# Splitting feed-forward weights by whole 2048-column slots instead of half slots

## What was changed

Outside of the mixing stages and of the six slots of seven products, a slot of a feed-forward from its seventh half on is copied by one ScalarE instruction of 2048 columns and subtracted by one VectorE instruction of 2048 columns. Both are issued at the even half's place in the order; at the odd half's place nothing is done. ScalarE now waits until TensorE has finished half n-3, n being the even half. The signals rise by 2, at the end of the whole instruction.

```diff
+def whole_slot(h):
+
+    return any(up + 6 <= h < up + 4 * UB + FT - 2 for up in UPS)
@@ ScalarE, split(l, h)
+                if whole_slot(h) and n > 7:
+                    if n % 2 == 0:
+                        act.wait_ge(raw_full[s], (n // 2 // RAW + 1) * 32)
+                        act.wait_ge(half_done, n - RING + 2)
+                        A(w_hi[:, n % RING:n % RING + 2, :].rearrange("p s m -> p (s m)"), raw[:, s, :],
+                          ACT.Copy).then_inc(hi_done, 2)
+                    return
@@ VectorE, split(l, h)
+                if whole_slot(h) and n > 7:
+                    if n % 2 == 0:
+                        dve.wait_ge(hi_done, n + 2)
+                        TT(w_lo[:, n % RING:n % RING + 2, :].rearrange("p s m -> p (s m)"), raw[:, s, :],
+                           w_hi[:, n % RING:n % RING + 2, :].rearrange("p s m -> p (s m)").bitcast(F32),
+                           ALU.subtract).then_inc(lo_done, 2)
+                    return
```

## The computation

```python
def rmsnorm(x, g):
    return x * lax.rsqrt(jnp.mean(x * x, axis=-1, keepdims=True) + EPS) * g

def swiglu(h, w_in, w_out):
    gu = h @ w_in
    g, u = gu[..., :D_FF], gu[..., D_FF:]
    return (jax.nn.silu(g) * u) @ w_out

for l in range(DEPTH):
    x = x + 0.5 * swiglu(rmsnorm(x, norm_ffn1[l]), ffn1_w_in[l], ffn1_w_out[l])
    z = rmsnorm(x, norm_mix[l]) @ mix_w_in[l]
    ...
    x = x + y @ mix_w_out[l]
    x = x + 0.5 * swiglu(rmsnorm(x, norm_ffn2[l]), ffn2_w_in[l], ffn2_w_out[l])
return rmsnorm(x, norm_final)
```

## Where the time went without the edit

| | |
|---|---|
| time, median of 3 | 907.9 us (907.88 to 907.93) |
| profiled execution's own time | 907.8 us |
| its span | 906.1 us |
| PE busy | 897.4 us, 99% |
| DVE busy | 620.3 us, 68% |
| ACT busy | 507.4 us, 56% |
| TensorE's own waits for others | 2.7 us in all |
| DMA, mean | 193 GB/s |
| granted TensorE clock | 0.999 |

### One profiled run, no edit

How to read it: one execution, slowest core, us unless ns; L and a number is a source line. 1 busy time by engine, 2 the same in 40 slices (tenths; PEclk the granted TensorE clock), 3 DMA queues, 4 the chain that set the end, 5 groups by cost and what they waited for, 6 DMA issues and landing times.

```text
span 906.1 us, 12882 instructions
## 1 busy us (share of the span) xinstructions
PE 897.4 (99%) x4935; PEld 743.1 (82%) x4935; DVE 620.3 (68%) x729; ACT 507.4 (56%) x741; POOL 371.8 (41%) x574
## 2 busy tenths in 40 slices
PE   9999999999999999999999999999999999999997
PEld 7888888888878888887888888888888888888886
DVE  5555665458976578868965656653888855789597
ACT  6544454458766456646464445445677654656474
POOL 3488999894510000000055889988734100000000
PEclk9999999999999999999999999999999999999999
DMA  9786555544256677684559665555344476785751
GB/s 281 196 271 188 186 184 180 175 160 142 94 194 200 196 251 230 229 283 159 186 175 246 186 188 186 186 186 186 120 160 143 139 221 196 263 270 188 267 175 46
DMA packets 138381, 174.60 MB, mean 193 GB/s; under 512 B 18760, under 2 KB 110032, under 8 KB 138320
## 3 DMA queue, kind: packets, MB, share of 16 engines
q1 hardware_dynamic: 138032, 173.24, 59.7%
q10 hardware_dynamic: 288, 0.53, 0.2%
HBM read 172.70 MB, written 1.05 MB: 192 GB/s over the span
## 4 chain that ended last, share of the span: by engine, by line
PE 95%; DVE 3%; issue 1%; DMA 1%; ACT 1%; SPq 0%; ACTq 0%; DVEq 0%
PE bank L501 29%; PE bank L503 29%; PE bank L502 29%; PE bank L606 2%; DVE w_lo L1319 1%; PE bank L511 1%; PE bank L833 1%; DVE s_lo L1348 1%; DMA raw<-in_ffn_w_in 1%; PE bank L861 0%; PE bank L851 0%; PE bank L874 0%; PE bank L716 0%; ACT w_hi L1007 0%; PE bank L937 0%
## 5 line engine op out<-in xcount | busy, mean ns | idle before, releaser
L1324 DVE TENSOR_TENSOR w_lo<-raw,w_hi 128x1024 fp32r<-128x1024 f32 x278 | 351.0, 1271 | 214.4 <-ACT w_hi L1016 214.2
L1016 ACT ACTIVATE w_hi<-raw 128x1024 fp32r<-128x1024 f32 x278 | 292.7, 1061 | 242.0 <-PE bank L503 223.2
L501 PE MATMUL bank<-w_hi,x_hi 128*128 128x512 f32 x856 | 336.5, 393 | 0.0
L503 PE MATMUL bank<-w_hi,x_lo 128*128 128x512 f32 x856 | 333.5, 390 | 0.0
L502 PE MATMUL bank<-w_lo,x_hi 128*128 128x512 f32 x856 | 333.2, 389 | 0.0
L501 PEld LDWEIGHTS bank<-w_hi,x_hi 128*128 128x128 f32 x856 | 160.7, 188 | 35.2 <-issue 2.5
L503 PEld LDWEIGHTS bank<-w_hi,x_lo 128*128 128x128 f32 x856 | 160.7, 188 | 33.7
L502 PEld LDWEIGHTS bank<-w_lo,x_hi 128*128 128x128 f32 x856 | 160.8, 188 | 32.3
L1664 POOL TENSOR_TENSOR rstd_c<-ms_c,neg_half 128x2 f32<-128x2 f32 (+1 forms) x7 | 7.7, 1106 | 394.9 <-DVE ms_c L1367 394.9
L501 PE MATMUL bank<-w_hi,h_hi 128*128 128x512 f32 (+1 forms) x283 | 111.0, 392 | 0.0
L503 PE MATMUL bank<-w_hi,h_lo 128*128 128x512 f32 (+1 forms) x283 | 109.7, 387 | 0.0
(11 more groups left out here) (231 smaller groups left out, 886.9 us busy)
## 6 DMA issues: line engine op xcount, KB each, us to landing
raw<-in_ffn_w_in SPq DMA_DIRECT2D x172, 512.0 KB
raw<-in_ffn_w_out SPq DMA_DIRECT2D x32, 1024.0 KB
raw<-in_mix_w_in SPq DMA_DIRECT2D x12, 1024.0 KB
raw<-in_mix_w_out SPq DMA_DIRECT2D x8, 1024.0 KB
sums_b<-in_ffn_w_out SPq DMA_DIRECT2D x16, 512.0 KB, 6.9
raw<-in_ffn_w_out SPq DMA_DIRECT2D x12, 512.0 KB
area<-in_ffn_w_out SPq DMA_DIRECT2D x8, 512.0 KB, 6.4
raw<-in_ffn_w_out SPq DMA_DIRECT2D x12, 256.0 KB
```

The source lines that it names most:

```text
L501: mm(o, hi_a, hi_b, start=first, stop=False)
L503: return mm(o, lo_a, hi_b, start=False, stop=last)
L1016: A(w_hi[:, n % RING, :], raw[:, s, (n % 2) * 1024:(n % 2) * 1024 + 1024], ACT.Copy).then_inc(hi_done, 1)
L1324: TT(w_lo[:, n % RING, :], raw[:, s, (n % 2) * 1024:(n % 2) * 1024 + 1024], w_hi[:, n % RING, :].bitcast(F32), ALU.subtract).then_inc(lo_d ...
```

## On the chip

Slower: a run takes 1.4% more time than it did.

The changed kernel takes 921.17 us (median of 4 runs, 919.97 to 922.30) against 907.91 us before: ratio 1.0144, interval 1.0129 to 1.0159, so 13.3 us slower.

What follows compares the result with a forecast made beforehand. TensorE, busy 897.4 of 906.1 us, was taken to bound the kernel. To 908 us the prediction added 8.4 us of late slots (4.2 in each layer) and 0.7 by estimate, forecasting 917.0 us, range 911.5 to 922.

Steps and rivals of the forecast that it cites:

- Nothing to gain from cheaper splits: Whole kernel: TensorE waits for others only 2.7 us, so cheaper copies and subtractions can gain next to nothing.
- No loss where VectorE has room: First feed-forwards and most of the others: 1.1 us of slack is left after the later, longer split; nothing is lost.
- The waits: Up projection of the second feed-forwards, where VectorE is full: late slots cost some 4.2 us per layer, 8.4 in both.
- 3.3 us at slot 42: Second feed-forward's up projection: VectorE's queue reaches slot 42 at 391.4 and ends it at 393.7, 3.3 us late.
- 0.9 us at slots 26 and 30: Same up projection, earlier sums: these slots should cost about another 0.9 us in the same way.
- The queue: VectorE from slot 36, released at 366.88 and split at 371.1: 20.3 us of work before slot 42, ended at 393.7.
- 0.7 for stretched subtractions and a sum's split: Estimated 0.7 us where VectorE's subtractions are stretched or a sum's split stands before a slot.
- The picture of one full queue: Second feed-forwards' up projection: VectorE, working almost without a pause, makes slots late, some 4.2 us in each layer.

## Review

### Why the prediction was right, and what it left out

The main cause of the 13.3 us: a whole slot (two halves, 2048 columns of weights) is released for its copy one half later and is ready at best 4.2 us after its release (copy 1.92, subtraction 2.29 us), where TensorE needs it after about 5.4 us (24 matmuls, 0.2265 us apart); in the up projection of each layer's second feed-forward, VectorE and ScalarE have more other work in their queues than that slack, so TensorE waits 8.6 us in six waits, which with what those waits bring after them make up the loss. That the loss lies only there is shown by one run: with slots 26 to 42 of that projection split by halves again and all other slots whole, the kernel took 908.76 us, beside 908.25 us before on the same chip.

**Nothing to gain from cheaper splits: right.** VectorE and ScalarE work 18 and 19 us less, and the 85 slots left whole in that run gained nothing: TensorE was busy 99% of the time before.

**No loss where VectorE has room: right.** The first feed-forwards and the down projections showed no wait for a whole slot, though the subtractions are slower in places there (up to 2.85 us, against 2.29). The slack covers that: from the start of slot 36's copy to the end of its subtraction the trace has 4.31 us (368.57 to 372.88), 1.1 us less than 5.4, as the prediction had it.

**The waits: right in sum.** The prediction had 4.2 us in each layer, the trace has 0.77 + 1.41 + 2.15 = 4.33. It placed 3.3 us at slot 42 and 0.9 us at slots 26 and 30; the chip had 2.15 us at slot 42, 1.41 at slot 40, 0.77 at slot 26 and none at slot 30. The 3.3 us answer to the waits at slots 40 and 42 together, 3.56 us: the wait at slot 40, which the prediction did not see, moved TensorE's need of slot 42 back. The queue was followed well: slot 42 was forecast ready 26.8 us after slot 36's release (393.7 - 366.9), and was ready 27.2 us after it (395.77 - 368.57).

**What was mis-sized is the price of a wait.** The sum took 8.4 us of waits plus 0.7 for stretched subtractions and a sum's split, 9.1 in all, and 13.3 were lost. No wait answers to the 0.7; outside the two stretches the profile lost some 0.6 us, none of it in waits for a whole slot. Two terms are missing. First, each wait costs more than its idle time: matmuls overlap (each takes 0.39 us, one starts every 0.23), so the idle time counts only from the end of the last, and the first matmul after it is slower (0.47 to 0.50 us). Around the wait of 1.41 us the start-to-start gap is 387.97 - 386.18 = 1.79 us instead of 0.23, 1.56 us lost, and then 0.1 us more until the pace is back. That is nearly 0.3 us a wait, some 0.8 us in each layer. Second, the clock: the wait of 2.15 us came 6 us after one of 1.41 us, and the granted clock was then 0.50 for about 3 us, in both layers: eight matmul starts took 399.26 - 395.82 = 3.44 us instead of 8 x 0.2265 = 1.81, so 1.6 us more, of which 0.1 is the return to full pace already counted. Together 4.3 + 0.8 + 1.5 = 6.6 us a layer; the trace shows each second feed-forward to lose 6.7. The prediction took the clock for constant. That the time still fell inside the range is due to the range's upper bound, 5 us above the forecast, and not to a term for either.

The Trainium skill, "TensorE: Matmul & The Clock Gate", section "What's actually happening", says that the throttled state is the default and that activity releases it, and lists two states, 1.2 and 2.4 GHz. This case's trace agrees as far as it goes: granted 1.00 through the waits of 0.77 and 1.41 us, 0.50 from the end of the wait of 2.15 us on, 1.00 again after some 3 us of matmuls, nothing lasting in between.

**That the low clock hangs on the long wait was tested, in part.** With the weight sums of half 41 moved behind slots 42 and 44, the waits were 0.8, 1.4 and 0.8 us (the last two as far apart as before), the clock stayed at 1.00 in the stretch, and the kernel took 916.84 us. With a wait of 1.5 us as the longest (halves everywhere, only the release late; or only the copies whole), it stayed at 1.00 as well. So waits of up to 1.5 us did not bring it down here; 1.41 and 2.15 us in close succession did. Which of the two counted, the length of one or the sum, stays open. In the runs that removed the long wait the low clock went with it, so its price of about 3 us in all hangs on the waits.

**What the parts of the change cost.** The later release alone, with half instructions: +4.5 us (912.75). With the copies whole as well: +7.6 us (915.89). With the subtractions whole as well, the change: +13.3 us, of which the low clock accounts for about 3. No one part is to blame; each takes a piece of the same slack.

The profiles say the same of the stretch alone. All kernels do the same 4935 matmuls in the same order, so each start can be set beside that of the kernel before; the growth of the lag over each second feed-forward's up projection is what the stretch lost.

| kernel | lost in the stretch, us: first layer, second layer |
|---|---|
| the change | 6.7, 6.8 |
| halves again in the stretch | 0.0, 0.0 |
| half 41's weight sums made later | 3.9, 4.0 |
| copies whole, subtractions by halves | 3.8, 3.9 |
| later release alone | 2.2, 2.2 |
| weight sums left out but for 16 columns | 2.9, 2.8 |
| hidden-tile sums left out too | 1.6, 1.6 |

What each profile lags beyond that, 0.5 to 2.9 us, lies in the first 100 us and, most of all in the last kernel, in the mixing stages.

**The picture of one full queue was too simple.** With 8.1 us of weight sums a layer taken from VectorE, the kernel still took 914.96 us, beside 907.86 before. With the hidden-tile sums gone too, waits of 1.1 us a layer remained in this stretch although VectorE had idle time (914.15 us, of which 2.7 us were waits in the mixing stages, where nothing had been edited). The timelines give the reason, which no run tested by itself: ScalarE's copy of a slot stands, in program order, behind a copy that waits for VectorE's sums, which stand behind the slot before. The lateness is handed on through both queues.

### What to carry to other kernels

Joining two instructions saves their fixed cost, but the first half's result then comes at the end of both, and if the buffer is handed over in one piece the start moves too. Before joining, compare the time from release to need with the sum of the joined instructions plus all that stands in the same queues in the fullest stretch, not on average; join only where it fits. When pricing a wait of TensorE, add what it takes to get back to full pace (here nearly 0.3 us a wait), and look whether the clock may fall after it.

### What the runs showed of the hardware

- The fixed cost saved by joining is small: two ScalarE copies of 1024 columns take 2 x 1.06 us, one of 2048 takes 1.92, so 0.20 us; on VectorE 2 x 1.23 against 2.29, so 0.17 us. The Trainium skill, "VectorE: DVE Perf Modes", section "The TRN2 errata — SBUF-src ops pay a fixed extra latency per instruction", states that the extra cost is fixed for each instruction and not a factor, with about 150 cycles as the measured fixed term of a copy; the trace agrees in kind.
- One wait of 2.15 us, 6 us after one of 1.41 us, was followed by some 3 us at the lower clock; waits of 1.4 and 1.5 us with no longer one near them were not.
